# Norm factor moved into the row copies of a routed expert layer, and a new order of the first loads

**Profiler page.** One profiled execution on the slowest core, in us unless ns is written; L12 is line 12 of the kernel. 1 busy time (PEld: TensorE's weight loads), 2 busy tenths in 40 slices (PEclk: granted clock), 3 DMA queues, 4 the chain that ended last, 5 costly groups with the idle time before them and its releaser, 6 DMA issues.

```text
span 1236.3 us, 13535 instructions
## 1 busy us (share of the span) xinstructions
PE 1119.4 (91%) x5082; PEld 532.6 (43%) x5082; DVE 400.1 (32%) x1022; ACT 250.1 (20%) x558; POOL 108.8 (9%) x178
## 2 busy tenths in 40 slices
PE   2898899999999789988999979999898799889997
PEld 0444455455546443332333344445655433233334
DVE  3332205245355621111111164463755311111114
ACT  4221110333223500000000131243545000000001
POOL 0000020101000301000110110000002011001110
PEclk9898999999999989988999989999998899899999
DMA  8854483424574936999869852121039599999972
GB/s 359 345 204 175 182 315 145 166 110 159 225 329 196 426 115 275 426 426 426 366 268 387 347 232 77 68 83 71 1 124 420 197 427 427 426 406 429 416 278 102
DMA packets 32694, 326.21 MB, mean 264 GB/s; under 512 B 6109, under 2 KB 7261, under 8 KB 14720
## 3 DMA queue, kind: packets, MB, share of 16 engines
q1 hardware_dynamic: 21744, 295.94, 58.0%
q0 software_dynamic: 10896, 29.52, 6.4%
HBM read 312.97 MB, written 22.28 MB: 271 GB/s over the span
## 4 chain that ended last, share of the span: by engine, by line
PE 79%; DMA 12%; DVE 5%; ACT 2%; issue 1%; POOL 1%; DVEq 0%; ACTq 0%; POOLq 0%
PE bank L1860 21%; PE bank L1769 14%; PE bank L1876 10%; PE bank L1761 9%; DMA arena<-in_moe 7%; PE bank L2060 7%; DMA ring<-in_proj 4%; PE bank L1695 2%; PE bank L1820 1%; PE bank L1982 1%; PE bank L1811 1%; PE bank L1917 1%; ACT hT L877 1%; PE bank L2027 1%; PE bank L2044 1%
## 5 line engine op out<-in xcount | busy, mean ns | idle before, releaser
L1860 PE MATMUL bank<-arena,cT 128*64 128x512 f32 x880 | 249.5, 618 | 10.3 <-DMA arena<-in_moe 5.2
L1769 PE MATMUL bank<-ring,hT 128*128 128x512 f32 x384 | 169.8, 598 | 3.0 <-ACT hT L794 3.0
L1860 PE MATMUL bank<-ring,cT 128*64 128x512 f32 x464 | 151.6, 608 | 9.2 <-DMA arena<-in_moe 5.1
L1860 PEld LDWEIGHTS bank<-arena,cT 128*64 128x64 f32 x880 | 79.8, 143 | 134.9 <-issue 134.9
L1876 PE MATMUL bank<-arena,hT 128*64 128x512 f32 x512 | 113.4, 595 | 11.6 <-ACT hT L877 10.3
L1761 PE MATMUL bank<-hT,ring 128*128 128x384 f32 x320 | 111.8, 510 | 10.2 <-DMA ring<-in_proj 7.7
L1472 DVE TENSOR_TENSOR hT<-bank,hT 128x512 f32<-128x512 f32 x21 | 14.5, 692 | 302.8 <-PE bank L1860 302.8
L1769 PEld LDWEIGHTS bank<-ring,hT 128*128 128x128 f32 x384 | 72.3, 192 | 89.1 <-issue 87.5
L1761 PEld LDWEIGHTS bank<-hT,ring 128*128 128x128 f32 x320 | 62.8, 199 | 56.6 <-issue 10.4
L2060 PE MATMUL bank<-cT,ring 128*128 128x384 f32 x256 | 85.0, 487 | 0.0
L1860 PEld LDWEIGHTS bank<-ring,cT 128*64 128x64 f32 x464 | 48.0, 140 | 84.5 <-issue 84.5
(11 more groups left out here) (316 smaller groups left out, 1180.5 us busy)
## 6 DMA issues: line engine op xcount, KB each, us to landing
arena<-in_moe SPq DMA_DIRECT2D x66, 2048.0 KB, 20.4
ring<-in_proj SPq DMA_DIRECT2D x41, 2048.0 KB, 10.6
ring<-in_moe SPq DMA_DIRECT2D x30, 2048.0 KB, 19.9
y_rows<-cT POOLq DMA_DIRECT2D x12, 512.0 KB, 8.0
arena<-y_rows POOLq DMA_DIRECT2D x12, 512.0 KB, 6.2
h_rows<-hT POOLq DMA_DIRECT2D x6, 512.0 KB, 7.5
arena<-in_hyconst SPq DMA_DIRECT2D x1, 2432.0 KB, 15.1
xT<-in_x SPq DMA_DIRECT2D x1, 1536.0 KB, 11.4
```

The source lines that it names most:

```text
L1769: ins = mm(ps[:, :], src[:, k, P * i : P * i + P], w[:, k, :], start=k == 0, stop=k == KD - 1)
L1860: ins = mm(psum[kind][rows, :], mo["hS"][:, k, rows], w[side].rearrange("p (k n) -> p k n", k=KD)[:, k, :], start=k == 0, stop=k == KD - 1)
```

**Old kernel.**

| what | us |
|---|---|
| time, median of 3 runs (1234.82 to 1238.42) | 1235.33 |
| the profiled execution: its time, its span | 1238.11, 1236.3 |
| PE busy | 1119.4 (91%) |
| DVE busy | 400.1 (32%) |
| ACT busy | 250.1 (20%) |
| POOL busy | 108.8 (9%) |
| chain that ended last: PE, DMA, DVE | 79%, 12%, 5% |
| first projection product starts at | 43.65 |
| layer 0: last output product of the mixer ends, first gate product starts | 406.82, 442.32 |
| layer 1: the same | 938.83, 973.52 |

**Computes.**

```python
def rms_norm(x, g):
    y = xf * lax.rsqrt(jnp.mean(xf * xf, axis=-1, keepdims=True) + EPS)
    return (y * g.astype(jnp.float32)).astype(x.dtype)
...
def modulate(x, shift, scale):
    return x * (1.0 + scale) + shift
...
def hier_moe(h, w_grp, b_grp, w_rt, b_rt, w_gate, w_up, w_down):
    g_prob = jax.nn.softmax((t @ w_grp + b_grp).astype(jnp.float32), axis=-1)
    g_p, g_i = lax.top_k(g_prob, 1)
    e_logits = (t @ w_rt + b_rt).astype(jnp.float32).reshape(-1, N_GROUPS, EXP_PER_GROUP)
    e_logits = jnp.take_along_axis(e_logits, g_i[:, :, None], axis=1)[:, 0]
    e_p, e_i = lax.top_k(jax.nn.softmax(e_logits, axis=-1), TOP_K)
    wts = g_p * e_p / jnp.sum(e_p, axis=-1, keepdims=True)
...
    hid = jax.nn.silu(a) * u * gates[..., None].astype(t.dtype)
    y = jnp.einsum('tef,efd->td', hid, w_down)
...
        mp = (moe_w_grp[l], moe_b_grp[l], moe_w_rt[l], moe_b_rt[l], moe_w_gate[l], moe_w_up[l], moe_w_down[l])
        ctx = ctx + m_ctx[5] * hier_moe(modulate(rms_norm(ctx, norm2_g[l]), m_ctx[3], m_ctx[4]), *mp)
        lat = lat + m_lat[5] * hier_moe(modulate(rms_norm(lat, norm2_g[l]), m_lat[3], m_lat[4]), *mp)
```

**Modification.** The first loads are now 202 columns of parameters, 257 columns of constants and x; the filter's inputs follow the third modulation block, the other parameters and constants the sixth block. The sums come first on TensorE, the filter's products later, and the lower bound of the recurrence is computed beside the convolution's transforms. Ahead of the experts, the gained rows are transposed without norm factor and shift; the factor is applied per token in the row copies. The shift of latent tokens is added when a tile's transposed rows are copied, and the difference to the context's shift is added to the 128 context rows on VectorE. The group is chosen with reductions and comparisons, the tile count by rounding, the pick matrices of the first tile are made before the tile table, and TensorE loads the first loop bounds ahead of the slot products.

```diff
 STEPS0 = [
-    ("hf1",), ("sum1",), MODS[0], ("hf2",), *MODS[1:MOD_FIRST], ("apply1",),
-    *project("hy0"), ("hf3",), *MODS[4:6], ("G",),
+    ("sum1",), *MODS[0:3], ("hf1",), MODS[3], ("apply1",),
+    *project("hy0")[:1], ("hf2",), *project("hy0")[1:], ("hf3",), *MODS[4:6], ("G",),
...
-    *out_half(0, 1)[5:7], ("scale_heads", UNITS[-1][1]), out_half(0, 1)[7], *last_half(0, 0),
+    ("shift_logits", 0), *out_half(0, 1)[5:7], ("scale_heads", UNITS[-1][1]), out_half(0, 1)[7], ("shift_sum", 0), *out_half(0, 0),
...
+    after[13] = [("shift_sum", 1)]
...
-STEPS1 = [*first_projections(), *attention(), *last_half(1, 1)]
+STEPS1 = [("shift_logits", 1), *first_projections(), *attention(), *out_half(1, 1)]
...
         @block.sync
         def _(sp):
-            sp.dma_start(par[:, :], params_d).then_inc(params_in, 16)
-            sp.dma_start(con[:, :], consts_d).then_inc(consts_in, 16)
-            sp.dma_start(hy["hyc"][:, 0:T], hyconst_d[:, 0:T]).then_inc(filter_in, 16)
-            sp.dma_start(hy["hyp"], hypar_d).then_inc(filter_in, 16)
+            sp.dma_start(par[:, 0:first_params], params_d[:, 0:first_params]).then_inc(params_in, 16)
+            sp.dma_start(con[:, 0:first_consts], consts_d[:, 0:first_consts]).then_inc(consts_in, 16)
             sp.dma_start(xT[:, :, :], x_d).then_inc(x_in, 16)
...
                     sp.dma_start(ring[:, s, :], proj_d[n]).then_inc(slot_loaded[s], 16)
+                    if n == MOD_FIRST - 2:
+                        sp.dma_start(hy["hyc"][:, 0:T], hyconst_d[:, 0:T]).then_inc(filter_in, 16)
+                        sp.dma_start(hy["hyp"], hypar_d).then_inc(filter_in, 16)
+                    if n == MOD_FIRST + 1:
+                        sp.dma_start(par[:, first_params:], params_d[:, first_params:]).then_inc(params_rest, 16)
+                        sp.dma_start(con[:, first_consts:], consts_d[:, first_consts:]).then_inc(consts_rest, 16)
                     if n == MOD_FIRST:
                         sp.dma_start(hy["hyc"][:, T:], hyconst_d[:, T:]).then_inc(hyconst_in, 16)
...
-                full(pool, "rk", layer)
-                pool.wait_ge(rs_ready, 2 * layer + 2)
-                for k in range(KD):
-                    nc.gpsimd.tensor_tensor(hT[:, k, :], hT[:, k, :], rs[:, :], ALU.mult).then_inc(scaled, 1)
...
-                for i in range(NT):
+                for i in (1, 2, 0):
...
-                link(nc.scalar.activation(ln_tok, bank(*name)[:, T : T + NT], ACT.Ln, bias=eps, scale=1.0 / D))
+                nc.scalar.activation(ln_tok, bank(*name)[:, 0:NT], ACT.Ln, bias=eps, scale=1.0 / D).then_inc(free_of(*name), 1)
+                freed(act, *name)
                 nc.scalar.activation(rs_tok, ln_tok, ACT.Exp, scale=-0.5).then_inc(token_rs, 1)
                 full(act, "rk", layer)
                 nc.scalar.activation(mo["rk"], bank("rk", layer)[:, 0:T], ACT.Copy).then_inc(free_of("rk", layer), 1)
-                nc.scalar.activation(rs[:, :], bank(*name)[:, 0:T], ACT.Ln, bias=eps, scale=1.0 / D).then_inc(free_of(*name), 1)
-                freed(act, *name)
-                nc.scalar.activation(rs[:, :], rs[:, :], ACT.Exp, scale=-0.5).then_inc(rs_ready, 1)
-                if layer == 0:
-                    modulation(*LATE_MODS[0][1:])
-                for k in range(KD):
-                    act.wait_ge(scaled, count * KD + k + 1)
-                    for s, seg in enumerate(SEGS):
-                        nc.scalar.activation(hT[:, k, seg], hT[:, k, seg], ACT.Identity,
-                                             bias=mod[:, layer, 24 + k, s : s + 1]).then_inc(h_by_act, 1)
-                if layer == 0:
-                    modulation(*LATE_MODS[1][1:])
...
                 for half in range(2):
                     for i in range(NT):
                         full(act, "ht", layer, i, half)
-                    for i in range(NT):
-                        nc.scalar.activation(h_rows[:, half, i, :], bank("ht", layer, i, half)[:, :], ACT.Copy).then_inc(free_of("ht", layer, i, half), 1)
+                    act.wait_ge(token_rs, layer + 1)
+                    for i in range(1, NT):
+                        nc.scalar.activation(h_rows[:, half, i, :], bank("ht", layer, i, half)[:, :], ACT.Copy,
+                                             scale=rs_tok[:, i : i + 1]).then_inc(free_of("ht", layer, i, half), 1)
+                if layer == 0:
+                    for i in range(2):
+                        freed(act, "ht", 0, 0, i)
+                    for step in LATE_MODS:
+                        modulation(*step[1:])
...
-            act.wait_ge(lb_diff, 1)
-            nc.scalar.activation(omlb, omlb, ACT.Exp).then_inc(lb_exp, 1)
...
                 elif kind == "zt":
+                    act.wait_ge(lb_diff, 1)
+                    nc.scalar.activation(omlb, omlb, ACT.Exp).then_inc(lb_exp, 1)
...
-                for k in range(KD):
-                    for s in range(2):
-                        shift = mod[:, layer, 24 + k, s : s + 1]
-                        if k == 0:
-                            ins = V.tensor_scalar(shift_part[:, s, :], w_rt[:, k, :], shift, None, ALU.mult)
-                        else:
-                            ins = V.scalar_tensor_tensor(shift_part[:, s, :], w_rt[:, k, :], shift, shift_part[:, s, :], ALU.mult, ALU.add)
-                    if k < KD - 1:
-                        link(ins)
-                ins.then_inc(shift_parts, 1)
+                shift = mod[:, layer, 24 : 24 + KD, :]
+                link(V.tensor_tensor(products, w_rt.unsqueeze(2).to_broadcast([P, KD, 2, BLK]), shift.unsqueeze(3).to_broadcast([P, KD, 2, BLK]), ALU.mult))
+                link(V.tensor_reduce(shift_part, products.rearrange("p k s e -> p s e k"), AX_X, ALU.add))
+                V.tensor_tensor(shift_delta.unsqueeze(2), shift[:, :, 0:1], shift[:, :, 1:2], ALU.subtract).then_inc(shift_parts, 1)
...
+            def context_rows(layer, half):
+                for i in range(NT):
+                    full(dve, "ht", layer, i, half)
+                V.scalar_tensor_tensor(h_rows[:, half, 0, :], bank("ht", layer, 0, half)[:, :], rs_tok[:, 0:1], ada[:, half, :],
+                                       ALU.mult, ALU.add).then_inc(free_of("ht", layer, 0, half), 1)
...
+                for half in range(2):
+                    freed(dve, "delta", layer, half)
+                dve.wait_ge(token_rs, layer + 1)
+                full(dve, "rk", layer)
+                context_rows(layer, 0)
                 full(dve, "rt", layer)
                 for i in range(NT):
                     ins = V.scalar_tensor_tensor(lg[:, i, :], bank("rt", layer)[:, FOLD * i : FOLD * i + 20], rs_tok[:, i : i + 1],
                                                  shift_logit[:, min(i, 1), 0:20], ALU.mult, ALU.add)
                 ins.then_inc(free_of("rt", layer), 1)
                 freed(dve, "rt", layer)
-                link(V.tensor_copy(l8[:, :, 0:NG], lg[:, :, 0:NG]))
-                for i in range(NT):
-                    link(V.max(m8[:, i, :], l8[:, i, :]))
-                    link(V.max_index(i8[:, i, :].bitcast(U32), m8[:, i, :], l8[:, i, :]))
-                link(V.tensor_copy(f8, i8.bitcast(U32)))
-                V.tensor_tensor(e4, lg[:, :, 0:NG], m8[:, :, 0:1].to_broadcast([P, NT, NG]), ALU.subtract).then_inc(route_max, 1)
-                link(V.tensor_tensor(oh, iota[:, 0:NG].unsqueeze(1).to_broadcast([P, NT, NG]), f8[:, :, 0:1].to_broadcast([P, NT, NG]), ALU.is_equal))
-                g14 = g1.rearrange("p i (g e) -> p (i g) e", g=NG)
-                oh4 = oh.rearrange("p i g -> p (i g)").unsqueeze(2).to_broadcast([P, NT * NG, EPG])
-                link(V.tensor_scalar(g14, oh4, 1.0e30, 1.0e30, ALU.mult, ALU.subtract))
-                link(V.tensor_tensor(ml, lg[:, :, NG:20], g1, ALU.add))
+                groups, best, first_of = lg[:, :, 0:NG], mo["best"].unsqueeze(2), mo["first_of"].unsqueeze(2)
+                link(V.tensor_reduce(mo["best"], groups, AX_X, ALU.max))
+                V.tensor_tensor(e4, groups, best.to_broadcast([P, NT, NG]), ALU.subtract).then_inc(route_max, 1)
+                link(V.tensor_tensor(mo["among"], groups, best.to_broadcast([P, NT, NG]), ALU.is_equal))
+                link(V.scalar_tensor_tensor(mo["among"], mo["among"], -float(2 * NG), iota[:, 0:NG].unsqueeze(1).to_broadcast([P, NT, NG]), ALU.mult, ALU.add))
+                link(V.tensor_reduce(mo["first_of"], mo["among"], AX_X, ALU.min))
+                link(V.tensor_tensor(mo["among"], mo["among"], first_of.to_broadcast([P, NT, NG]), ALU.not_equal))
+                link(V.scalar_tensor_tensor(ml.rearrange("p i (g e) -> p i g e", g=NG), mo["among"].unsqueeze(3).to_broadcast([P, NT, NG, EPG]), -1.0e30,
+                                            lg[:, :, NG:20].rearrange("p i (g e) -> p i g e", g=NG), ALU.mult, ALU.add))
                 for i in range(NT):
                     link(V.max(m8[:, i, :], ml[:, i, :]))
```

(108 more changed lines are left out.)

121 lines of the change are left out of this document (55 added, 66 removed).

**Effect.** Change in run time: -1.6%.

| | before | after |
|---|---|---|
| time, median of 4 runs each | 1235.61 us (1234.82 to 1238.42) | 1216.74 us (1214.71 to 1217.38) |
| ratio after/before, 95% interval | | 0.984 (0.9821 to 0.986) |
| the profiled execution: time, span | 1238.11, 1236.3 | 1214.71, 1212.9 |
| granted TensorE clock over the span | 0.964 | 0.972 |

The change takes 18.9 us off the median.

The account below looks back on a forecast made before the run. The prediction took the start and both layers' routing to carry the change, with matmuls and weight loads elsewhere only shifting. Start 6.5, layer 1 8.5 and layer 0 5 us sum to 20 us: 1215.5 us, range 1209 to 1223.

Parts of the forecast that it names:

- Layer 1's routing: Layer 1, mixer's end to pick product: GpSimd's scaling, slow VectorE operations and maximum searches go; pick product 8 to 9 us earlier.
- roughly 1 us before the logits: Layer 1, ahead of the group choice: the part of the routing gain expected before the logits, roughly 1 us.
- Layer 0's routing: Layer 0, ahead of the experts: the same 8 us on VectorE, less about 2.5 us and other small items, net 5 us.
- the late modulations: Layer 0's routing: their copies wait for the second context copy and column sums stand behind their transposes, about 2.5 us back.
- The bound loads: Layer 0, before the gate: TensorE's loads of loop bounds, part of 3.07 us idle, move earlier, perhaps 0.5 us gained.
- The start: Kernel start to first projection: x first and fewer constants free the fourth modulation block's slot early, 6 to 7 us gained.
- The shift products: TensorE products for the context rows' shift: claimed to add about 1 us on TensorE, counted in layer 0's net.
- The later load waits: Expert loop behind the gate: weights are prefetched before either gate, so these waits shift with it; no size of their own.

**Why the prediction was right in sum, and which of its terms were not.**

**The main cause.** The change took 18.9 us off, 1235.61 to 1216.74. About three quarters of that is the new way ahead of the experts: with the old start put back the rest of the change alone measured 1222.26 us, ratio 0.9878 (0.985 to 0.9907), 14 to 15 us. The new order of the first loads alone, put into the old kernel, gave 1231.53 us, ratio 0.9963 (0.9947 to 0.998), 4.8 us. The parts add up to the whole (1.22% and 0.37% against 1.6%). The routing is shorter because GpSimd's scaling is gone from ahead of the column sums and the group choice takes 5.00 us instead of 9.24 to 9.92.

**Why the routing is shorter.** In the old kernel two paths of about the same length led to the column sums: GpSimd's scaling of the activations (7.71 us in layer 1) with ScalarE's shift and the transposes behind it, and VectorE's group choice, slowed by that scaling. The chain took the first in layer 1 and the second in layer 0, and with the new start put into the old kernel it took them the other way round. The change shortens both. With the factor in the row copies the rows are transposed at once, and the choice went from 9.24 to 5.00 us in layer 1. Putting needless GpSimd products of 1.07 us beside the new choice brought it back to 7.55 us. So some 2.55 of the 4.24 us were the neighbour, and the rest fewer operations; this split is an estimate, as the old choice beside a quiet GpSimd was not run. The time of that kernel was 2.9 us higher, with intervals that overlap, and GpSimd's row writes went out some 6 us later in it, so the time cannot be put down to the choice alone. The operations that suffered went from about 0.2 to 0.44 to 1.01 us; reductions and top-8 searches did not. The Trainium skill says in "SBUF — State Buffer", section "SBUF: two separate sides", that a GpSimd operation that reads SBUF and a VectorE operation with two SBUF inputs, or GpSimd and one in a two-port mode, take turns on one shared port pair, and that the loser waits for the other's whole instruction. The traces agree: no slowed operation grew by more than 0.81 us, within one GpSimd product of 1.07.

**Layer 1's routing** was forecast at 8.5 us: 1 before the logits, 4 in the choice, 1 in the transposes, 2.5 in the table. It measured 7.26: the choice 4.24, the wait for the sums 1.17, the table 2.44. The step that failed is "roughly 1 us before the logits": they came 0.59 us later after the mixer's end (6.53 to 7.12 us; in layer 0 0.47 us earlier). Up to the last of the raw logits both kernels took 4.9 us in layer 1, but the transposes of the second half of the rows (1.53 us) now stand in TensorE's queue between these and the product that the logits are read from.

**Layer 0's routing** was forecast at the same 8 us less about 2.5 for the late modulations. It measured 4.72. The wait was named rightly and sized a little low: the column sums came 3.11 us later after the count, and with the second context copy moved ahead of the logits these 3.11 us went away. **The bound loads**, moved ahead of the slot products, were forecast at 0.5 us in layer 0. The idle time ahead of the gate fell by 1.67 us in layer 0 and 1.27 in layer 1, but the pick product ahead of it took 0.90 and 0.65 us longer (granted clock 0.68 in both layers, against 0.77 and 0.75), so 0.77 and 0.62 were left between pick product and gate.

**The start** was forecast at 6 to 7 us. The mechanism held: x landed at 8.21 us, the slot was freed at 19.46 instead of 29.21 us, the fourth block landed at 29.75 (29 to 31 was forecast) and the first projection product starts 6.46 us earlier. One step missed: the sums were to end near 14 us and ended at 17.12. And the term was oversized as a gain in time: 4.8 us. Within that projection the lead fell from 6.46 to 5.09 us: 0.79 us of filter products moved in among its matmuls, and its first 16 matmuls took 7.70 us where they took 7.11. The granted clock up to the projection was 0.88, against 0.96 in the old kernel, and the product of the fourth modulation block just ahead of it took 3.64 us where it took 2.40. With the new start alone the lead fell in the same way, from 6.20 to 4.50 us, and 5.16 were left at the end of layer 0's mixer.

**The shift products**, which bring the difference of the two shifts into the context rows, were forecast at "about 1 us on TensorE", and this term was sized wrong most of all: layer 0's mixer grew by 1.5 us and layer 1's by 3.4, and by 4.7 in the trace of the change. In layer 1 the stretch from the last projection to the last run of output products takes 60.3 us in all four kernels with the new routing, and 56.8 in the two without. Of these 3.6 us the products themselves take 2.00; the rest are matmuls some 27 us behind them, which take 6.19 us at a granted clock of 0.72 where they took 4.52 at 1.00. What sends the clock down there is not shown. About 0.2 us left the mixer elsewhere. The 1.3 us beyond that are no part of this term: in the trace of the change a stretch ahead of the products took 9.27 us at 0.82 where it took 7.64 at 1.00 and another was 0.3 us shorter, and with the old start put back the mixer's first products took 23.8 us where they took 22.5, as they did with the new start alone in the old kernel, without these products. So the mixer of layer 1 takes 206.24 and 206.21 us in these two, 204.90 and 204.88 in the other two kernels with the new routing, 201.54 before and 202.81 with the start alone.

**What was not in the sum.** The first gate product of each layer ran wholly at 2.4 GHz (granted clock 1.00) and took 13.95 us, where it took 16.63 and 15.57. That is 4.3 us of gain that the forecast did not have, nearly what the shift products cost in both layers. With the start order alone these products took 15.28 and 15.65 us, with the routing alone 13.95: it comes with the routing. What sets it is not shown. The idle time just ahead fell from 3.07 and 2.02 us to 1.40 and 0.75, but it does not decide: after 1.46 us of idle time the product of layer 0 took 15.65 us at 0.89 in the kernel with the earlier context copy, and 13.96 at 1.00 in the one with the needless GpSimd products. A second such item is the third projection of layer 0's mixer: its first 16 matmuls took 5.43 us at a granted clock of 1.00, where they took 8.31 at 0.65, 2.9 us of gain. With the start alone they took 8.04 and with the routing alone 7.03; all three kernels with both show 5.43. Why is not shown.

**The later load waits** were said to shift with the gate. They did: the first full gate product behind them came 17.5 us earlier in the trace and the gate itself 12.6 earlier. Of the 4.8 us between these 2.7 is the gate's clock. The rest is no shorter waiting: behind the first gate product TensorE was idle about as long as before (11.8 against 11.5 us) and busy 2.5 us less with the same matmuls (granted clock 0.97 against 0.95). With the gate 4.14 us earlier still, by the earlier context copy, that point came only 0.24 us earlier: 1.6 us went with the clock of the first gate product and 2.2 with that of the matmuls behind it. Whether the clock or the arrival of weights sets that point is not separated.

So the forecast of 20 us against 18.9 measured is right in its main mechanism, and its sum is near in part by luck. The logits were 1.6 us too good, the start 1.5 to 2, the shift products about 4; against that stand 4.3 us from the gate's clock, 2.9 from the third projection's and 2.2 from the matmuls behind the gate, and none of these gains was in the forecast. These are figures of the two traces, whose spans differ by 23.4 us where the medians differ by 18.9.

**What to carry to other kernels.**

When an elementwise pass stands ahead of transposes on the critical path, look whether its factor can be applied later, in a copy that has to be made anyway; then see what the engine's silence does for its neighbours, here an estimated 2.55 us for VectorE. A gain of some microseconds at a load or a buffer is to be read again one stage later: here the start lost 1.4 of 6.5 us within one projection, 0.8 to products that moved in and 0.6 to a lower clock, and products "of 1 us" in the middle of a mixer cost 3.4. A mixer that is 4.7 us longer is not 4.7 us of new products, either: the same stretch read in every kernel with and without them parts their cost from clocks that fall elsewhere. What is freed early in one place (a buffer released by a late copy) can decide the next wait: moving one 0.75 us copy took 3.11 us out of layer 0's routing.

**What the runs showed of the hardware.**

- VectorE operations on 12 to 48 columns with two inputs in SBUF take 0.17 to 0.21 us alone, and three of those beside GpSimd products of 1.07 us took 0.84 to 1.01 us, while another on 48 columns kept 0.21; a cast of 24 columns went from 0.18 to 0.44. TENSOR_REDUCE (0.17) and MAX8 (0.18) were not slowed.
- The first 64 matmuls after the routing took 13.95 us at a granted clock of 1.00, and 15.28 to 16.63 at 0.84 to 0.91; the idle time just ahead of them (0.75 to 3.07 us) does not sort the cases: 1.46 us gave 1.00 in one kernel and 0.89 in another.
- A 2 MB block issued into busy queues took 10.29 us where it took 7.59, and still landed 7 us earlier since it was issued 9.75 us earlier.
